# Half of the next expert item's gate product, moved ahead of the current item's last two scatters

### What does this kernel compute?

```python
def expert_block(args):
    tok, e = args
    xb = hf[tok]
    a = jax.nn.silu(xb @ w_gate[e]) * (xb @ w_up[e])      # 2048 -> 512
    return a @ w_down[e]                                  # 512 -> 2048
...
out = jnp.zeros((n_tok, dm), hf.dtype).at[buf_tok].add(ys * buf_w[:, None])
```

### What does the change do?

`project` gets a list of chunks, so that its two halves (one slot each) can be issued apart. The first half of the next item's gate stands behind the current item's fourth `down` and ahead of its scatters 2 and 3; the second half stays at the head of the next item. For the first item the first half is issued ahead of the loop. Inside the loop PE reads the next item's load count from the table as well, between `act_turn` and the first `down`.

```diff
--- before.py
+++ after.py
@@ -1925,9 +1925,10 @@
             pe.sem_inc(S["swt_ps"], 1)
             pe.sem_inc(S["sc_ps"], 1)
 
-            def project(part, i, loads):
-                pe.wait_ge(S[("gate_sb", "up_sb")[part]], i + 1)
-                for c in range(2):
+            def project(part, i, loads, chunks=(0, 1)):
+                if 0 in chunks:
+                    pe.wait_ge(S[("gate_sb", "up_sb")[part]], i + 1)
+                for c in chunks:
                     s_ = EXP_SLOT[2 * part + c]
                     pe.wait_ge(full[s_], loads * 16 + 16 * FILLS[s_])
                     wv = chunk3(s_)
@@ -1990,11 +1991,11 @@
                     pe.matmul(bank, swt[:, t * P:(t + 1) * P], ys_hi[:, n], start=True, stop=False)
                     pe.matmul(bank, swt[:, t * P:(t + 1) * P], ys_lo[:, n], start=False, stop=True).then_inc(S["sc_ps"], 1)
 
-            def out_of_expert(i, loads, fresh, more):
+            def out_of_expert(i, loads, fresh, ahead):
                 down(0, i, loads, fresh)
                 down(1, i, loads, fresh)
                 pe.wait_ge(S["swt_sb"], i + 1)
-                if more:
+                if ahead is not None:
                     pe.wait_ge(S["xt_sb"], i + 2)
                 else:
                     pe.wait_ge(S["sc_free"], i * 8 + 1 + SC0)
@@ -2002,13 +2003,16 @@
                 down(2, i, loads, fresh)
                 scatter(1, i)
                 down(3, i, loads, fresh)
+                if ahead is not None:
+                    project(0, i + 1, ahead, (0,))
                 scatter(2, i)
                 scatter(3, i)
 
+            pe.wait_ge(S["xt_sb"], 1)
+            project(0, 0, 1, (0,))
             with pe.Fori(0, n_last) as i:
                 loads = pe.value_load(tab_l[:, bass.ds(i, 1)], min_val=1, max_val=NE)
-                pe.wait_ge(S["xt_sb"], i + 1)
-                project(0, i, loads)
+                project(0, i, loads, (1,))
                 swr_turn(i)
                 pe.wait_ge(S["sel_ok"], i + 2)
                 gather()
@@ -2016,17 +2020,17 @@
                 sums(i)
                 next_turn(i)
                 act_turn(i)
-                out_of_expert(i, loads, None, True)
+                ahead = pe.value_load(tab_l[:, bass.ds(i + 1, 1)], min_val=1, max_val=NE)
+                out_of_expert(i, loads, None, ahead)
             i = n_last
             fresh = pe.value_load(tab_new[:, bass.ds(i, 1)], min_val=0, max_val=1)
             loads = pe.value_load(tab_l[:, bass.ds(i, 1)], min_val=1, max_val=NE)
-            pe.wait_ge(S["xt_sb"], i + 1)
-            project(0, i, loads)
+            project(0, i, loads, (1,))
             swr_turn(i)
             project(1, i, loads)
             sums(i)
             act_turn(i)
-            out_of_expert(i, loads, fresh, False)
+            out_of_expert(i, loads, fresh, None)
 
 
 # ---- launch: one core; inputs and outputs as the reference has them ----
```

### What did one profiled run look like?

One profiled execution on the slowest core, in us unless ns is written; L12 is line 12 of the kernel. 1 busy time (PEld: TensorE's weight loads), 2 busy tenths in 40 slices (PEclk: granted clock), 3 DMA queues, 4 the chain that ended last, 5 costly groups with the idle time before them and its releaser, 6 DMA issues.

```text
span 1645.8 us, 23155 instructions
## 1 busy us (share of the span) xinstructions
PE 1369.5 (83%) x8499; PEld 786.5 (48%) x8500; DVE 904.9 (55%) x1777; ACT 526.2 (32%) x812; POOL 51.6 (3%) x68
## 2 busy tenths in 40 slices
PE   7999999999999999787776777767787767767675
PEld 6788887788888888322222222222222222222221
DVE  5798887378766644454443534435354534435343
ACT  6544454466553333121121212212122212112112
POOL 6000000000000010000000000000000000000001
PEclk9998999999999999799798988988899988889887
DMA  9832665655565646699999999999959999999995
GB/s 251 210 116 90 197 192 179 183 166 154 179 216 193 242 168 249 247 428 428 430 428 428 429 429 428 428 429 429 422 249 428 428 429 428 429 428 428 428 428 229
DMA packets 104383, 522.63 MB, mean 318 GB/s; under 512 B 19953, under 2 KB 24385, under 8 KB 79633
## 3 DMA queue, kind: packets, MB, share of 16 engines
q1 hardware_dynamic: 102352, 519.12, 80.3%
q0 software_dynamic: 1264, 1.83, 0.5%
q10 hardware_dynamic: 720, 1.06, 0.2%
HBM read 515.42 MB, written 2.10 MB: 314 GB/s over the span
## 4 chain that ended last, share of the span: by engine, by line
PE 56%; DMA 36%; DVE 2%; ACT 2%; issue 2%; SPq 1%; POOL 0%; PEldq 0%; DVEq 0%; ACTq 0%
DMA ring<-in_expert_w_down 33%; PE pb L1976 10%; PE pb L1634 7%; PE pb L1635 7%; PE pb L1637 6%; PE pb L1786 4%; PE pb L1787 4%; PE pb L1789 4%; PE pb L1990 3%; PE pb L1937 3%; PE pb L1991 2%; DMA r<-in_expert_w_up 2%; PE pb L1671 1%; PE pb L1680 1%; PE pb L1905 1%
## 5 line engine op out<-in xcount | busy, mean ns | idle before, releaser
L1976 PE MATMUL pb<-r,z 128*32 128x512 f32 x528 | 181.7, 802 | 131.9 <-DMA ring<-in_expert_w_down 129.7
L1491 DVE TENSOR_TENSOR ypk_r<-pb,z_r 128x512 fp32r<-128x512 f32 x128 | 88.6, 692 | 255.4 <-ACT z_r L792 255.4
L1634 PE MATMUL pb<-ring_r,ht_r 128*128 128x512 f32 x512 | 209.4, 409 | 2.8 <-ACT ring_r L528 1.5
L792 ACT ACTIVATE z_r<-pb 128x512 fp32r<-128x512 f32 x128 | 76.6, 598 | 369.6 <-PE pb L1976 369.6
L923 DVE TENSOR_TENSOR ring_r<-ring,ring_r 128x1024 fp32r<-128x1024 f32 x128 | 155.4, 1224 | 59.2 <-ACT ring_r L528 56.0
L528 ACT ACTIVATE ring_r<-ring 128x1024 fp32r<-128x1024 f32 x128 | 134.7, 1058 | 155.6 <-PE pb L1637 130.6
L1976 PE MATMUL pb<-ring,z 128*32 128x512 f32 x528 | 181.6, 802 | 0.0
L1498 DVE TENSOR_TENSOR xa<-xa,pb 128x512 f32<-128x512 f32 x256 | 164.2, 681 | 7.6 <-PE pb L1991 7.3
L1990 PE MATMUL pb<-z_r,ht_r 128*128 128x512 f32 x264 | 128.8, 488 | 30.4 <-DVE xa L1498 17.8
L1637 PE MATMUL pb<-ring_r,ht_r 128*128 128x512 f32 x512 | 138.9, 393 | 0.0
L1990 PEld LDWEIGHTS pb<-z_r,ht_r 128*128 128x128 f32 x264 | 52.9, 200 | 170.1 <-DVE xa L1498 108.9
(11 more groups left out here) (371 smaller groups left out, 1918.3 us busy)
## 6 DMA issues: line engine op xcount, KB each, us to landing
ring<-in_w_in SPq DMA_DIRECT2D x128, 512.0 KB, 3.7
s<-in_expert_w_gate SPq DMA_DIRECT2D x32, 2048.0 KB, 19.5
ring<-in_expert_w_gate SPq DMA_DIRECT2D x32, 2048.0 KB, 22.7
ring<-in_expert_w_up SPq DMA_DIRECT2D x32, 2048.0 KB, 23.8
r<-in_expert_w_up SPq DMA_DIRECT2D x32, 2048.0 KB, 27.0
r<-in_expert_w_down SPq DMA_DIRECT2D x31, 2048.0 KB, 15.8
ring<-in_expert_w_down SPq DMA_DIRECT2D x31, 2048.0 KB, 20.2
ring<-in_w_out SPq DMA_DIRECT2D x8, 2048.0 KB, 8.0
```

What stands on the lines that cost most here:

```text
L1491: v.tensor_tensor(ys_lo[:, n], pb[5 + n % 2][:], ys_hi[:, n].bitcast(F32), ALU.subtract).then_inc(S["dn_lo"], 1)
L1634: pe.matmul(pb[b0 + t][:], x_hi, w_hi[:, kk, :], start=(kt == 0), stop=False)
L1976: ins = pe.matmul(pb[5 + n % 2][32 * k:32 * k + 32, :], aTe[:, k, :], wv[:, n * BLK:(n + 1) * BLK], start=True, stop=True)
```

### What were the times without the change?

| what | value |
|---|---|
| median of three runs | 1643.71 us (1643.45 to 1647.08) |
| profiled execution: its own time, its span | 1647.59 us, 1645.8 us |
| PE, DVE, ACT busy over the span | 83%, 55%, 32% |
| chain that ended last, by engine | PE 56%, DMA 36%, DVE 2%, ACT 2% |
| chain, largest line | DMA ring<-in_expert_w_down 33% |
| DMA rate in 740 to 920 and 1400 to 1550 us | 428 and 429 GB/s, share 1.01 |
| `gate` transfers of one slot, items | 32, 33 (528 and 528 down matmul records, 32 for an item) |
| PE waits for a down transfer (L1976) in 720 to 1630 us | 129.7 us in 28 waits |

### What was expected?

The DMA was taken to set the expert loop's pace, 29.3 us per expert; only the stop counted, 4.0 us earlier less 2 to 3 us given back, leaving 1.2 to 1.8: 1642.2 us, range 1639.8 to 1645.0.

### Faster or slower?

Change in run time: -0.25%.

The changed kernel took 1641.14 us (median of 22 runs, 1637.68 to 1646.87) against 1644.68 us (22 runs, 1640.25 to 1649.02) of the kernel before, timed beside it: ratio 0.9975, 95% interval 0.9966 to 0.9984. By the ratio that is 4.1 us less, between 2.6 and 5.6; the two medians are 3.5 us apart.

The account below looks back on a forecast made before the run.

Parts of the forecast that it names:

- the stop: At the expert with two items: gate transfer issued 4.0 us earlier, 2 to 3 us given back, 1.2 to 1.8 left.
- nothing in the items that wait for the DMA: Expert loop: an earlier free slot only lengthens the queue, later scatters fit 5 us slack per item; no gain.
- the tail: Behind the last transfers: claimed to just move along with them, with no gain or loss of its own.

Follow-up runs that it names:

- a second comparison: The same changed kernel timed again against the kernel before, with nothing altered: 1642.80 us (12 runs), ratio 0.9989.
- eight stops: Every fourth item loads nothing and reuses the previous item's weights, 25 experts loaded: 1558.57 us on the kernel before, 1553.12 us on the changed one.

### Why was the prediction right, and which term was missing?

**The direction and the class were right.** A gain of 1.5 us to 1642.2 us was forecast, within 0.3% with a chance of 0.90. The change measured 0.9975 (0.9966 to 0.9984), 4.1 us less, and in a second comparison 0.9989 (0.9974 to 1.0005). The median, 1641.14 us, lies in the range, but the forecast gain lies outside the first interval: a term was missing, and that the median still fell into the range owes something to the range's width. The second interval holds the forecast gain, and no gain as well.

**Main cause: two instants at which the expert transfers begin, in the first item and at the one expert with two items.** The second item of that expert loads nothing, so the transfers stop there until PE hands back the first gate slot (the stop). When only this hand-back was put off to the second half of the gate, with PE's order and its clock as in the change, the kernel took 1.0006 (0.9995 to 1.0017) of the time before: the whole gain was gone (at the stop the transfer then went out 1.4 us later than in the kernel before). By the traces the two instants are worth 1.9 and 1.1 us; the other 1.2 us of the measured 4.1 have no cause shown.

**Right: nothing in the items that wait for the DMA.** The prediction said that an earlier free slot only lengthens the queue there. With every item loading its weights, so that the DMA never stops, the kernel took 1653.52 us with the change and 1652.58 us without it. From the first gate transfer to the last wait ahead of the stop it is 503.21 to 503.31 us in two traces each of the kernel before and of the change. One reading was wrong without harm to the sum: PE's wait for the weights stands ahead of the first of an item's four down products, not of the last.

**Right, and a little too high: the stop.** The prediction had the gate's transfer 4.0 us earlier, 2 to 3 us given back because the down slots come free too late, and 1.2 to 1.8 us left. The trace has 3.74 us, 2.6 us given back (the down slot is 0.8 us later, 24.57 instead of 23.77 us behind the last down) and 1.1 us left. At the second later wait for a down transfer, two traces of each kernel show 1.0 us on average. With eight stops instead of one, the time from stop to stop was 105.21 us before and 104.15 us with the change: 1.06 us a stop. The whole kernel with eight stops gained 5.5 us, where eight stops and the start would make 10; four runs each, which spread by up to 7 us, do not settle that.

**Missed: the start.** The prediction's sum had one term, the stop, and said of the first item nothing. There the first half of the gate is issued ahead of the loop, and the expert transfers, whose six slots are full, wait for just this half. From the last down transfer ahead of the loop to the first gate transfer it took 28.33, 27.76, 27.65 and 26.61 us in four traces without a half ahead of the loop, and 25.62 to 25.93 us in six with it: 1.9 us on average. PE's first gate matmul begins 0.8 us after the start of the DVE multiplication that makes its input where the half stands ahead of the loop, and 1.3 to 1.7 us after it at the loop's head. In three of the four traces without it the half took 3.64, 3.21 and 2.98 us instead of 1.92; the stretches of the first two show a granted clock of 0.50 there (1.2 of 2.4 GHz). In the fourth it took 1.92 us, and 26.61 us are 0.9 us more than the mean of the six: so much goes with the place alone, the rest with the clock. Start and stop together make 2.9 us; both intervals hold that.

**Not as simple as said: the tail.** The prediction let what lies behind the last transfers just move along. From the last wait for a down transfer to the end it took 48.2 and 53.8 us in two traces of the changed kernel, the longer with the granted clock at 0.50 for 12 us. That is more than the gain, and no trace ties it to the change.

**The rival that fell: a fuller PE.** The change raises the mean granted clock from 0.925 to 0.936; PE's waits for a down transfer are shorter with it (112.5 instead of 129.7 us in 28 waits). In an item that waits for nothing the new order costs 0.74 us (24.39 instead of 23.65 us). In the items that wait for the DMA neither reaches the time; at the stop the longer item shows as the 0.8 us by which the down slot comes later. The Trainium skill, Perfetto Trace Analysis, Optimization Strategies, says that in general the goal is to keep the matmul engine as busy as possible, and where it waits for others to optimize the engines that block the critical path. The run with the same order and clock and a late slot, 1.0006, shows that here the first alone bought nothing: the loop goes by the DMA's 429 GB/s. The Trainium skill, DMA: Bandwidth & Descriptors, Bandwidth, has 425 GB/s for a 16 MB transfer on one core; the trace agrees.

**The place ahead of the scatters isn't shown to pay.** With the half behind scatters 2 and 3, still ahead of the next turn of the loop, a stop was worth 1.04 us, and with eight stops the kernel took 1550.08 us, against 1553.12 us with the change and 1558.57 us without either. With one stop it took 0.9993 (0.9983 to 1.0002). Whether the change is better by the difference of 0.9993 and 0.9975 stays open: the traces give only 0.4 us for it.

### What carries over to other kernels?

In a loop that goes by the DMA, look for the moments at which no weight transfer can be under way (the first item, an item that loads nothing) and ask which instruction ends each; here only those paid for a slot handed back early. Then ask which slot is next: four transfers of 4.9 us each were covered, the fifth was late, and it took back two thirds of the 3.7 us. Ahead of the loop the first matmul began 0.8 us after the start of the multiplication that feeds it, at the loop's head 1.3 to 1.7 us, so the first piece of work that frees a buffer is worth drawing out of it.

### What did the runs show that was not expected?

The granted clock can rise and fall again within a few microseconds at a loop's head: 1.00 in 682 to 684 us, 0.50 in 686 to 688 us, with only four transposes on PE from 682 us to the first gate matmul at 684.67. The Trainium skill, TensorE: Matmul & The Clock Gate, Loop structure matters more than you think, says that the loop nest decides whether matmuls stay at the full clock; the traces agree in the main: ahead of the loop the half took 1.92 us in all seven traces, at the loop's head 2.98 to 3.64 us in three of four and 1.92 us in the fourth.

The landing of the last up transfer is not fixed by the program: 19.49 us and 21.03 us behind the last wait for a down transfer in two traces of the same kernel, and 20.95 to 21.10 us in four traces of the kernel before and of the variants with one stop. What follows the landing took 28.7 and 32.7 us in those two, the longer with the granted clock at 0.50 for 12 us. Runs of one kernel spread by 9 us (1637.68 to 1646.87), so a gain of 3 us needs the instants of several traces and not one pair of spans.
